# First slots loaded last, late h blocks shared, head 0 reordered, and output gate slots in groups of four

### Which function is being tuned?

```python
mod = silu(c) @ ada_w + ada_b               # D -> 3D: shift, scale, gate
h = rms_norm(x, norm_w) * (1 + scale) + shift
z = h @ w_in                                # A: q|k|v, gate, beta, decay; B: q, k, v, gate; merge gates
o_a = gated_delta_rule(conv_silu(qkv_a), decay, beta, s0)   # 8 heads, chunks of 64
o_a = rms_norm(o_a) * silu(gate_a)
o_b = band_attention(rms_norm(q), rms_norm(k), v, rel_bias) * silu(gate_b)
merged = sigmoid(m_a) * (o_a @ w_proj_a) + sigmoid(m_b) * (o_b @ w_proj_b)
y = x + gate * (merged @ w_out)
```

### Which lines change?

The first weight slots are loaded after the last ada tile (before: four of them ahead of the last two tiles), and 6 (then 2 more) are split around the late h blocks. The first step of h blocks 8 to 15 (`h_scale`) is done before the last shift column is there, and VectorE makes every second of their low parts. In head 0 the first slot of v comes third; head 0's steps stand 6 places later, and the gates of branch A 14 places later. The output gate slots stand in groups of four; each block of 512 columns is written to its own row of each group of 32 in one bank, the bank is copied once, and four matmuls with a selecting matrix (`pick`) spread the rows later, after the third block of `proj_a`. Splits may run ahead past gate slots.

```diff
     for h in range(HEADS):
-        slots += mixed([("unit", h, u, c) for u in range(3) for c in range(4)], fill, [2] * 8 + [1] * 4)
+        units = [("unit", h, u, c) for u in range(3) for c in range(4)]
+        if h == 0:
+            units.insert(2, units.pop(4))
+        slots += mixed(units, fill, [2] * 8 + [1] * 4)
...
-    counts = [2] * 52 + [1] * 8 + [0] * 4
-    for c in range(4):
-        end = 24 + 8 * c
-        counts[end] -= 1
-        counts[end + 1] += 1
+    counts = [2] * 16 + [4, 0] * 12 + [4, 0, 0] * 4 + [2] * 4 + [1] * 8
...
-EARLY = 4
+EARLY, EARLY_MORE = 6, 8
+HEAD0_LATE, GATES_LATE = 6, 14
...
-        while end < len(SLOTS) and end <= n + LEAD[PLACES[n]] and PART_BEFORE[end] < n:
+        while end < len(SLOTS) and sum(SPLIT[n + 1:end + 1]) <= LEAD[PLACES[n]] and PART_BEFORE[end] < n and (LAND_BEFORE[end] < n or SPLIT[LAND_BEFORE[end]]):
             end += 1
...
-    out[PAIR] = -1.0 * ((r % CH // 2 == c % CH // 2) & (r % CH > c % CH))
+    out[PICK] = r % 32 == c
...
+        SPREAD = end_of("proj_a", 2) + 2
...
-                    if PLACE[HEAD0] + GRID * h + at == place:
+                    if PLACE[HEAD0] + GRID * h + at + (HEAD0_LATE if h == 0 else 0) == place:
...  SyncE
-                if m == len(ADA) - 2:
-                    for n in range(EARLY):
-                        load(n)
                 sp.dma_start(wide_raw[:, m % ADA_RING, :], ...).then_inc(ada_landed[m % ADA_RING], 16)
-            for n in range(EARLY, len(SLOTS)):
+            for n in range(len(SLOTS)):
                 load(n)
+        def h_ready(eng, k):
+            eng.wait_ge(s["h_lo"], k + 1 if k < KT // 2 else KT // 2 + (k - KT // 2) // 2 + 1)
+            if k > KT // 2:
+                eng.wait_ge(s["h_lo_dve"], (k - KT // 2 + 1) // 2)
...  ScalarE
+            mod_row(3)
             for n in range(EARLY):
                 split_hi(act, n)
-            mod_row(3)
             for k in range(KT // 2, KT):
                 h_high(k)
+                if k == 11:
+                    for n in range(EARLY, EARLY_MORE):
+                        split_hi(act, n)
...  VectorE
-            def gate_row(c):
-                def go():
-                    dve.wait_ge(s["used"], LAST_SLOT["gate", c] + 1)
+            def gate_rows():
+                dve.wait_ge(s["used"], LAST_SLOT["gate", 3] + 1)
+                dve.tensor_copy(mrow[:, :], bank(NAT)).then_inc(s["gate_row"], 1)
+            def gate_pick(c):
+                def go():
                     if c:
                         dve.wait_ge(s["gate_ps"], c)
-                    dve.tensor_copy(mrow[:, :], ps[:, NAT, :]).then_inc(s["gate_row"], 1)
+                    dve.tensor_copy(pick[:, :], con[:, PICK, c:c + 1].to_broadcast([P, P])).then_inc(s["gate_pick"], 1)
...
-            steps += [(end_of("gate", c), gate_row(c)) for c in range(4)] + [(end_of("gate", c) + 4, gate_add(c)) for c in range(4)]
+            steps.append((end_of("gate", 3), gate_rows))
+            steps += [(SPREAD + 7 * c, gate_pick(c)) for c in range(4)] + [(SPREAD + 7 * c + 4, gate_add(c)) for c in range(4)]
...
+                if m in H_PLACES and m >= 53:
+                    h_scale(8 + 2 * ((m - 53) // 3))
+                    h_scale(9 + 2 * ((m - 53) // 3))
...
+            for k in (14, 15):
+                h_scale(k)
+            mod_row(3)
             for n in range(EARLY):
                 split_lo(dve, n, "lo_dve")
-            mod_row(3)
             mod_col(3)
             for k in range(KT // 2, KT):
                 h_block(k)
+                if k > 9 and k % 2 == 0:
+                    h_low(k - 1)
+                if k == 12:
+                    for n in range(EARLY, EARLY_MORE):
+                        split_lo(dve, n, "lo_dve")
+            h_low(KT - 1)
...  GpSimd
-            for k in range(KT // 2, KT):
+            for k in range(KT // 2, KT, 2):
                 h_low(k)
...  TensorE
             def gate_spread(c):
                 def go():
-                    pe.wait_ge(s["gate_row"], c + 1)
-                    mm(bank(NAT), ones[:, :], mrow[:, :], start=True, stop=True).then_inc(s["gate_ps"], 1)
-            steps += [(end_of("gate", c) + 3, gate_spread(c)) for c in range(4)]
+                    pe.wait_ge(s["gate_pick"], c + 1)
+                    if c:
+                        pe.wait_ge(s["gate_sb"], c)
+                    else:
+                        pe.wait_ge(s["mrg_a"], 3)
+                    mm(bank(NAT), pick[:, :], mrow[:, :], start=True, stop=True).then_inc(s["gate_ps"], 1)
+            steps += [(SPREAD + 7 * c + 2, gate_spread(c)) for c in range(4)]
...
-            steps += [(PLACE[HEAD0] + 8, beta_rows), (PLACE[HEAD0] + 10, beta_turn), (PLACE[HEAD0] + 17, cumulate)]
+            steps += [(PLACE[HEAD0] + GATES_LATE + 8, beta_rows), (PLACE[HEAD0] + GATES_LATE + 10, beta_turn), (PLACE[HEAD0] + GATES_LATE + 17, cumulate)]
...
-                if k == 0 and c:
-                    pe.wait_ge(s["gate_sb"], c)
-                mm(ps[32 * j:32 * j + 32, NAT, :], cz[:, k, :], landing(n), start=k < 4, stop=k >= KT - 4).then_inc(s["used"], 1)
+                mm(ps[32 * j:32 * j + 32, NAT, :], cz[:, k, 3 - c:35 - c], landing(n), start=c == 0 and k < 4, stop=c == 3 and k >= KT - 4,
+                   skip_group_check=True).then_inc(s["used"], 1)
...
-                if ui == 0 and quarter == 0:
-                    pe.wait_ge(s["h_lo"], 4 * c + 4)
+                if ui < 2:
+                    h_ready(pe, 4 * c + quarter)
```

More of the change, by code:

```diff
@@ L220, in end_of @@
     return PLACE[LAST_SLOT[kind, b] + 1]
-IDENT, UPPER, BLOCK, PAIR, LEVEL2, ROWS_A, ROWS_B, STACK_A, STACK_B = 0, 1, 2, 3, 4, 7, 8, 9, 10
+IDENT, UPPER, BLOCK, PICK, LEVEL2, ROWS_A, ROWS_B, STACK_A, STACK_B = 0, 1, 2, 3, 4, 7, 8, 9, 10
 LEVELS = (2, 3, 4, 5, 6)
@@ L251 @@
 ada_used mhalf c_load con_load v_load x_load0 x_load1 wba_load row_load vec_ps cond x_ss x_e x_n xt_ps xt ada_row ada_cps ada_col
-h_full h_hi h_lo wba_hi wba_lo gates zeroed
+h_full h_hi h_lo h_lo_dve wba_hi wba_lo gates zeroed
 hi lo_dve lo_pool used act_link dve_link pool_link
@@ L258 @@
 kT_ps kT bias_load bias qk p_max p_exp p_inv pt_ps pt pv on_b otb_ps
-gate_row gate_ps gate_sb gb_load mrg_a mrg mT_ps m_hi m_lo x_tail0 x_tail1 y_sb y_out0 y_out1 cs_ps cs_sb cs_out
+gate_row gate_pick gate_ps gate_sb gb_load mrg_a mrg mT_ps m_hi m_lo x_tail0 x_tail1 y_sb y_out0 y_out1 cs_ps cs_sb cs_out
 """.split()
@@ L306, in hybrid_layer @@
         vecT = sb("vecT", [P, 2, P])
-        cz = sb("cz", [P, KT, 32])
+        cz = sb("cz", [P, KT, 35])
         gz = [P, HEADS, T]
@@ L321, in hybrid_layer @@
         mrow = sb("mrow", [P, SLOT])
-        ones = sb("ones", [P, P])
+        pick = sb("pick", [P, P])
         rows = sb("rows", [P, 2, P])
@@ L560, in go @@
                         if ui == 0:
-                            act.wait_ge(s["h_lo"], KT)
+                            h_ready(act, KT - 1)
                         act.wait_ge(s["act_ready"], ui)
@@ L853, in gate_last @@
                 act.activation(egl[:, :, :], gt[1][:, :, :], ACT.Exp).then_inc(s["gates"], 1)
-            g0 = PLACE[HEAD0]
+            g0 = PLACE[HEAD0] + GATES_LATE
             def tanh_set():
@@ L880, in _ @@
                     act.activation(wbs[:, :, 0, :], wba[:, :, :], ACT.Copy).then_inc(s["wba_hi"], 1)
+            mod_row(3)
             for n in range(EARLY):
                 split_hi(act, n)
-            mod_row(3)
             for k in range(KT // 2, KT):
                 h_high(k)
+                if k == 11:
+                    for n in range(EARLY, EARLY_MORE):
+                        split_hi(act, n)
             for n, slot in enumerate(SLOTS):
                 for ahead in turn_of(n):
-                    if ahead >= EARLY:
+                    if ahead >= EARLY_MORE:
                         split_hi(act, ahead)
@@ L1243, in _ @@
             dve.memset(onec[:, :], 1.0)
-            dve.memset(ones[:, :], 1.0)
             dve.memset(mhalf[:, :], -0.5).then_inc(s["mhalf"], 1)
@@ L1250, in _ @@
             dve.wait_ge(s["cond"], COND_STEP["cT"])
-            dve.tensor_copy(cz[:, :, 0], cv[:, :]).then_inc(s["cond"], 1)
+            dve.tensor_copy(cz[:, :, 3], cv[:, :]).then_inc(s["cond"], 1)
             def x_norm(t, k):
@@ L1271, in mod_col, with h_scale @@
                 dve.tensor_tensor(modT[:, at:at + 8], ps[:, TRN, 0:16].rearrange("p (b g) -> p b g", g=2)[:, :, 0], adab_cols[:, at:at + 8], ALU.add).then_inc(s["ada_col"], 1)
-            def h_block(k):
+            def h_scale(k):
                 if k % 8 == 0:
@@ L1278, in h_block @@
                     dve.wait_ge(s["xt"], 4 * T)
-                    dve.wait_ge(s["ada_col"], 2 * q + 2)
+                    dve.wait_ge(s["ada_col"], 2 * q + 1)
                     link(dve.tensor_scalar(hA[:, ks], modT[:, KT + 8 * q:KT + 8 * q + 8], 1.0, None, ALU.add))
                     link(dve.tensor_tensor(hA[:, ks], hA[:, ks], norm_col[:, ks], ALU.mult))
```

(37 more changed lines are left out.)

### What does the profiler show before the change?

How to read it: one execution, slowest core, us unless ns; L and a number is a source line. 1 busy time by engine, 2 the same in 40 slices (tenths; PEclk the granted TensorE clock), 3 DMA queues, 4 the chain that set the end, 5 groups by cost and what they waited for, 6 DMA issues and landing times.

```text
span 1088.2 us, 17346 instructions; the slowest of 8 cores (1073.0 to 1088.2 us)
## 1 busy us (share of the span) xinstructions
PE 969.8 (89%) x6584; PEld 683.1 (63%) x6584; DVE 507.7 (47%) x931; ACT 451.8 (42%) x975; POOL 547.6 (50%) x513
## 2 busy tenths in 40 slices
PE   2586866999999999999999999999999997998877
PEld 0131133768787787878787866886555555777644
DVE  1012245464635455455546484346202118448866
ACT  1231123545455454545454555443312113446654
POOL 2002235675757676757676687567312128542212
PEclk9989868999999999999999999999999998999999
DMA  9899942555656555655556477567764665678996
GB/s 242 257 313 276 315 134 63 141 160 135 167 139 166 134 153 134 163 138 144 154 128 173 124 207 222 162 192 210 205 182 151 179 194 156 158 220 218 291 268 221
DMA packets 137605, 200.99 MB, mean 185 GB/s; under 512 B 11293, under 2 KB 63766, under 8 KB 136884
## 3 DMA queue, kind: packets, MB, share of 16 engines
q1 hardware_dynamic: 129024, 184.59, 59.9%
q10 hardware_dynamic: 8052, 14.66, 4.3%
q0 software_dynamic: 448, 0.65, 0.5%
HBM read 197.20 MB, written 2.66 MB: 184 GB/s over the span
## 4 chain that ended last, share of the span: by engine, by line
PE 64%; DMA 16%; DVE 7%; POOL 6%; issue 4%; ACT 2%; SPq 1%; ACTq 0%; POOLq 0%; DVEq 0%
PE ps L1802 26%; PE ps L1826 16%; DMA wide_raw<-in_ada_w 9%; PE ps L1546 3%; POOL wlo L527 3%; PE ps L1787 3%; PE ps L1488 3%; PE ps L1797 2%; DMA raw<-in_w_in 2%; PE ps L1821 2%; DVE wlo L527 2%; DMA raw<-in_w_out 2%; PE ps L1617 1%; DVE H L527 1%; PE ps L1604 1%
## 5 line engine op out<-in xcount | busy, mean ns | idle before, releaser
L527 POOL TENSOR_TENSOR wlo<-raw,whi 128x512 fp32r<-128x512 f32 x213 | 292.0, 1381 | 261.8 <-ACT whi L520 261.2
L1802 PE MATMUL ps<-whi,H 128*128 128x512 f32 x892 | 326.6, 414 | 20.6 <-POOL wlo L527 9.1
L520 ACT ACTIVATE whi<-raw 128x512 fp32r<-128x512 f32 x340 | 208.9, 632 | 243.9 <-DMA raw<-in_w_in 124.1
L1802 PEld LDWEIGHTS ps<-whi,H 128*128 128x128 f32 x892 | 169.0, 190 | 90.8 <-issue 24.8
L527 DVE TENSOR_TENSOR wlo<-raw,whi 128x512 fp32r<-128x512 f32 x127 | 109.6, 868 | 186.6 <-ACT whi L520 186.1
L1802 PE MATMUL ps<-wlo,H 128*128 128x512 f32 x446 | 176.1, 395 | 0.0
L1826 PE MATMUL ps<-H,whi 128*128 128x512 f32 x352 | 119.6, 422 | 0.0
L1787 PE MATMUL ps<-wide_raw,cz 128*32 128x512 f32 x256 | 72.5, 744 | 46.6 <-DMA wide_raw<-in_ada_w 45.3
L527 POOL TENSOR_TENSOR Ol<-raw,Oh 128x512 fp32r<-128x512 f32 x69 | 93.3, 1361 | 40.8 <-ACT Oh L520 40.6
L1802 PEld LDWEIGHTS ps<-wlo,H 128*128 128x128 f32 x446 | 85.1, 191 | 12.2 <-issue 0.5
L1456 POOL TENSOR_TENSOR H<-xT,H 128x512 fp32r<-128x512 f32 x16 | 23.2, 1468 | 123.4 <-ACT H L819 123.4
(11 more groups left out here) (300 smaller groups left out, 1565.0 us busy)
## 6 DMA issues: line engine op xcount, KB each, us to landing
raw<-in_w_in SPq DMA_DIRECT2D x384, 256.0 KB, 3.4
wide_raw<-in_ada_w SPq DMA_DIRECT2D x64, 512.0 KB, 9.8
raw<-in_ada_w SPq DMA_DIRECT2D x64, 256.0 KB, 3.4
raw<-in_w_out SPq DMA_DIRECT2D x40, 256.0 KB, 7.4
raw<-in_w_proj_a SPq DMA_DIRECT2D x24, 256.0 KB, 4.9
raw<-in_w_proj_b SPq DMA_DIRECT2D x20, 256.0 KB, 4.9
sig<-in_x ACTq DMA_DIRECT2D x4, 1024.0 KB, 11.7
gA<-in_w_out SPq DMA_DIRECT2D x12, 256.0 KB, 7.8
```

The lines of the kernel that those rows point to most:

```text
L520: act.activation(by_block(part(n, 0)), by_block(landing(n)), ACT.Copy).then_inc(s["hi"], 1)
L527: eng.tensor_tensor(by_block(part(n, 1)), by_block(landing(n)), by_block(part(n, 0)).bitcast(F32), ALU.subtract).then_inc(s[sem], 1)
L1802: ins = mm(out, x, part(n, low), start=first and m == 0, stop=final and m == 2)
```

### What were the times without the change?

| what | value |
|---|---|
| median of 3 runs | 1091.59 us |
| the profiled execution, its time | 1089.98 us |
| its span on the slowest core, core 0 | 1088.2 us (cores 1073.0 to 1088.2) |
| TensorE busy | 969.8 us (89%) |
| GpSimd / VectorE / ScalarE busy | 547.6 / 507.7 / 451.8 us |
| read from HBM | 197.20 MB, mean 184 GB/s over the span |
| 81 to 108 / 108 to 120 us: DMA rate | 277 / 325 GB/s |
| 120 to 135 / 135 to 150 us: DMA rate | 306 / 262 GB/s |
| 150 to 165 us: VectorE / TensorE busy | 12.62 / 10.74 us of 15, granted clock 0.73 |
| 736 to 905 us: TensorE busy | 155.55 us of 169, granted clock 0.99, DMA 190 GB/s |

### What was predicted before the run?

The prediction took TensorE, busy 89% of the span, to bound the kernel. It summed 14 us (start) + 24 (gate slots) - 12 (losses) = 26, with slack about 29 us saved: 1063 us, 1046 to 1077 in 8 of 10 cases.

### Did it help?

Change in run time: +3.2%.

The changed kernel takes 1123.63 us, the median of 4 runs (1115.65 to 1125.81); the kernel before takes 1089.73 us over its 4 runs. The ratio is 1.0319, 95% interval 1.0284 to 1.0355: slower by 34 us, where 1063 us was forecast. In some executions the cores of one die run at a lower clock and the time is longer; ratios and intervals leave those out, medians count every run. The profiled execution took 1124.65 us; its slowest core is core 1, with a span of 1122.8 us.

The account below looks back on a forecast made before the run.

Parts of the forecast that it names:

- 20 us of matmuls saved: 64 output gate slots: 36.7 us of busy time become 16 groups of four costing 17 us, saving 20 us.
- 4 us of waits for adds saved: Output gate slots: TensorE's 4.1 us of waits for the adds between blocks go as well.
- 8 to 12 us lost as kv slots land late: Gate groups: the next kv slot is loaded behind four more gate slots, so TensorE waits in most groups, 8 to 12 us.
- 2 us lost for late spreads: Gate stretch: spreads that now stand among projections cost 2 us.
- 1 us per group: Gate groups: TensorE waits some 1 us for the kv slot in most groups.
- The way to the other side: Head 0, six places later, pushes head 1; each gate group waits 3 us; 48 us lost, ending at 1101 us; slower 0.03.
- the burst of loads: Gate groups: six loads of 0.8 us, landing and split take about 8 us, against 7 us of TensorE work.
- 12 us or more of the 24 us: Gate slots: 24 us saved in matmuls and waits for adds, less 12 us for late kv slots and spreads.
- the hand-over from the ada loads to the heads: Kernel start, where TensorE waits for the last ada tile, h blocks and decay gates: 3.3 + 9 + 2 = 14 us saved.
- three parts: At the start: 3.3 us for four loads taken after the ada stream, 9 us for h ready sooner, 2 us for decay gates.
- 2 us for the decay gates: At the start: of TensorE's 2.71 us idle for the decay gates, 2 us were counted as saved.
- The clock: Clock effects: nothing was counted, so no size.

### Why was the prediction wrong?

**The main cause.** The forecast was a gain of about 29 us; the kernel became 3.19% slower. The cause is the new look-ahead rule of the splits, which counts only split slots and so reaches over the unsplit gate slots. Put alone into the kernel before, it gave a ratio of 1.0329; taken alone out of the changed kernel, it brought 1.0319 down to 0.9980; and with the gate slots in pairs, 1.0268 with it stands against 0.9909 without it. Three comparisons give +3.3%, +3.4% and +3.6%. ScalarE, VectorE and GpSimd then wait for the landing of a kv slot that is loaded behind gate slots, whose places come free only when TensorE has used the gate slots before them; the attention copies that TensorE needs next stand behind that wait. TensorE waited 13.9 us in two places for a copy of ScalarE that takes 0.4 us (qT, the turned queries of one attention head), and 8.4 and 7.9 us for two copies of finished k and v columns. The granted clock falls with the standstill: with the rule alone in the kernel before, 17 us of the 31 us that the gate stretch grew by were idle time and 14 us were the same matmuls at a lower granted clock. That it is this loop, and not splitting early as such, was shown by loading the two kv slots ahead of the four gate slots with the rule kept: ratio 0.9947. The Trainium skill, page "PSUM — Partial Sum Buffer", section "Engine vs sequencer instructions", states that the queues of ScalarE, VectorE and GpSimd are strictly first in, first out; the trace agrees, as ScalarE's qT copy started 1.0 us after the start of a split that had waited 6.37 us for its data.

**The step that failed.** The prediction counted four effects at the gate slots: 20 us of matmuls saved, 4 us of waits for adds saved, 8 to 12 us lost as kv slots land late, and 2 us lost for late spreads. The look-ahead rule, one line of the diff, got no term at all. The late landing was charged to TensorE as 1 us per group, as if the other engines could do something else meanwhile. The way to the other side did name groups waiting 3 us for their kv slot, with 1101 us, but gave it a chance of 0.03, and its mechanism was the burst of loads; with that burst kept and the old rule, the kernel took 1084.69 us.

**The gate matmuls.** The prediction took 36.7 us of busy time down to 17. It became 22.35 us on core 0: 14 us saved, not 20, as some groups were stretched (1.7 to 2.2 us instead of 1.07) and others came in parts of one to three slots. The clock was not the reason on that core: in the group of 2.2 us it was 1.00, no record of a gate matmul took over 0.62 us, and the last slot of that group was awaited for 1.0 us. The mechanism was right: one slot alone takes 1.02 us and four on different column tiles 1.07. The Trainium skill, page "TensorE: Matmul & The Clock Gate", section "Why this matters for your kernels", gives 2.38 times for three tiles of 32 columns by 512; three took 1.06 us here, in float32, against 1.02 us for one, which is 2.9 times, and the measurement decides.

**What the groups are worth.** The prediction let the groups keep 12 us or more of the 24 us that it counted for them. With the look-ahead rule of the kernel before in both, groups of four had a ratio of 0.9980 to the kernel before and pairs 0.9909: nothing kept. In the kernel with groups and the old rule TensorE waited 16.8 us for GpSimd's low parts from 740 to 940 us, 5.4 us in the kernel before. The traces show two ways in which it was given back. The kv slots behind a group are split too late for a group that lasts only 1 us, while GpSimd does attention steps in between; and the new list has no kv slots left between the second and third blocks of `proj_a`, where the old one had four, so that TensorE waited 5.0 us for VectorE's merge there, on every core. That these two are all of it is argued from the traces, not tested apart.

**The waits for the adds between the gate blocks.** They were to go, and they did: 4.1 us before, none after.

**The start.** The prediction had 14 us for the hand-over from the ada loads to the heads; the start's changes alone gave 6.7 us (3.4 to 10.1). Two of the three parts that were counted did come: TensorE's waits for ada tiles from 130 us on fell from 7.9 to 4.2 us, where 3.3 us had been counted for the four other loads ahead of the last tiles, and the 9.8 us of idle time before the beta rows went. The third, 2 us for the decay gates, turned round. Not counted was what took their place: the first split slots, now loaded last and split by the same VectorE and GpSimd that make the late h blocks, cost 6.7 us of waits, and the wait for the decay gates grew from 2.7 to 4.6 us although they stand 14 places later. Which engine's work made these late is read from the releasers in the trace, not tested apart.

**The clock.** Nothing was counted for it. In the gate stretch the granted clock fell from 1.00 to 0.87, a mix of the levels of 2.4 and 1.2 GHz; in the 2 us behind a wait of 7.0 us it was 0.50. TensorE's busy time there stayed at 141 us though its gate matmuls took 14 us less. Part of that is two kv slots that now lie inside the stretch; the rest goes with the clock. With the same list of slots and the old rule the busy time was 133.9 us at 0.96, 7.1 us less, and the idle time 27.3 us less. With the rule alone in the kernel before, it was 13.6 us of busy time and 17.1 us of idle time that came on top.

### What carries over to other kernels?

On an engine that takes its instructions in order, a wait for a transfer that is put far ahead delays everything behind it: before widening a look-ahead, follow what the awaited transfer itself hangs on, and if that is the slowest engine's progress, the steps which that engine needs must stand in front of the wait. A look-ahead counted in one kind of item stretches over the others, so look at the distance that comes out in the real list. And matmul time saved by packing is worth only what the neighbours can be made ready sooner: here 14 us of it became none.

### What did the runs show of the hardware?

Four float32 matmuls of 128x32 by 128x512 on four column tiles took 1.07 us together, where one takes 1.02 us at the same clock. A stop of 7 us cost more than itself: the two records of a score matmul behind it took 2.07 us at a granted clock of 0.50, where the same pair takes 1.02 us at full clock. Over the gate stretch of the kernel before with the new look-ahead alone, 17.1 us more of idle time came with 13.6 us more of busy time for the same matmuls.
